# Identity products in TensorE's waits, and a load moved behind three stores, in a hybrid decoder block

### Which function is being tuned?

```python
h = rms_norm(x, g_mix_pre)
(gq, gk, gv, gz, ga, gb, nq, nkv, ngate, sq, sk, sv, merge_logits) = split(h @ w_in)
y_a = gated_deltanet(gq, gk, gv, gz, ga, gb, ...)          # chunks of 64, a scan over the state
y_b = native_sparse_attention(nq, nkv, ngate, ...)         # compressed, selected, window
y_c = stick_breaking_attention(sq, sk, sv)
merged = gate[0] * (y_a @ w_br_gdn) + gate[1] * (y_b @ w_br_nsa) + gate[2] * (y_c @ w_br_sb)
x = x + rms_norm(merged @ w_out, g_mix_post)
x = x + rms_norm(square(relu(rms_norm(x, g_ff_pre) @ w_ff1)) @ w_ff2, g_ff_post)
```

### What does the change do?

A helper issues products of a 128x128 tile with itself, into PSUM that nothing reads: of the identity, or, at the start, of a tile of zeros that VectorE sets first. It is called at nine places on TensorE: at the start of the projections (24 products), ahead of the query columns (18), around the turn of the seventh tile of x (8 and 12), in the delta rule ahead of the fourth preparation tile (8) and of the first token turn (18), at the start of attention (26), and in the merge ahead of the turns of `merged` (18) and of `h2` (22). In `sp_delta` the load of svraw was issued ahead of the store of piece 9; it is now issued behind the store of piece 11.

```diff
--- before.py
+++ after.py
@@ -202,6 +202,11 @@
         overd = lambda ap: ap.unsqueeze(2).to_broadcast([P, GH, P])
 
 
+        def keep_busy(dst, n, src=ident[:]):
+
+            for _ in range(n):
+                nc.tensor.matmul(dst, src, src, start=True, stop=True)
+
         w_loaded = [sem("w_loaded0"), sem("w_loaded1")]
         w_high, w_split, tile_done = sem("w_high"), sem("w_split"), sem("tile_done")
         tile_evac = [sem("tile_evac0"), sem("tile_evac1")]
@@ -313,6 +318,7 @@
         XQ = P + CONV - 1
         xq = at("xq", 205.5, [GH, XQ])
         cw_in = at("cw_in", 192.5, [P])
+        zeros, zeros_set = at("zeros", 193.5, [P]), sem("zeros_set")
         normg = at("normg", 193, [GD])
         NCW = CONV * 3 * GH
         abn = scal(24, 256).rearrange("p (t c) -> p t c", c=32)
@@ -388,18 +394,24 @@
             own_tokens(bank, own_raw[OWN_BUF[u]]).then_inc(own_done, 1)
 
         def pe_proj(pe):
+            spare = PS[:, 7, 0:P]
+            pe.wait_ge(zeros_set, 1)
+            keep_busy(spare, 24, zeros[:])
             pe.wait_ge(consts_in, 32)
             pe_turn_x(pe, 0)
             pe_turn_x(pe, 1)
             pe.wait_ge(cw_loaded, 16)
             nc.tensor.transpose(PS[:, 5, 448:448 + NCW], cw_in[0:NCW, :], ident[0:NCW, 0:NCW]).then_inc(cw_tr, 1)
+            keep_busy(spare, 18)
             pe_own_q(pe)
             pe_turn_x(pe, 2)
             pe_turn_x(pe, 3)
             pe_own(pe, U_GZ, 6)
             pe_turn_x(pe, 4)
             pe_turn_x(pe, 5)
+            keep_busy(spare, 8)
             pe_turn_x(pe, 6)
+            keep_busy(spare, 12)
             pe_own(pe, U_NQ, 7)
             pe_turn_x(pe, 7)
             pe_own(pe, U_SQ, 4)
@@ -544,6 +556,7 @@
                                                   op0=ALU.mult, op1=ALU.add)
 
         def dve_proj(dve):
+            nc.vector.memset(zeros[:], 0.0).then_inc(zeros_set, 1)
             nc.vector.memset(eps_t, EPS).then_inc(eps_set, 1)
             dve_norm(dve)
 
@@ -685,6 +698,13 @@
             if n == PER_JOB - 1:
                 last.then_inc(half_done, 1)
 
+        def idle_slices(pe, i, n):
+
+            j, part = divmod(i, PER_JOB)
+            done = j if part else j - 1
+            pe.wait_ge(half_evac, done)
+            keep_busy(PS[:, 6 + (1 - j % 2 if part else j % 2), 0:P], n)
+
         def act_halves(act, lo, hi):
 
             for j in range(lo // PER_JOB, hi // PER_JOB):
@@ -753,13 +773,13 @@
             for piece in range(2 * AHEAD_IN, NST + AHEAD_IN):
                 if piece < NST:
                     piece_in(piece)
-                if piece == NST - 1:
+                piece_out(piece - AHEAD_IN)
+                if piece - AHEAD_IN == NST - 3:
 
                     GP.wait(sp, PAIRS - 1, "tokB")
                     for i in range(2):
                         sp.wait_ge(stored[i], 16 * (S_KC // 2))
                     sp.dma_start(svraw[:], staged[S_SV:S_SV + 4].rearrange("m p t -> p m t")).then_inc(sb_in, 16)
-                piece_out(piece - AHEAD_IN)
             GP.wait(sp, PAIRS - 1, "csB")
             for m in (0, 2):
                 sp.dma_start(skT[:, m:m + 2], staged[S_SK + m:S_SK + m + 2].rearrange("m p t -> p m t")).then_inc(
@@ -791,6 +811,8 @@
             for t in range(TB):
                 ab, x = t % 2, "AB"[t % 2]
                 s = slice(t * P, (t + 1) * P)
+                if t == 3:
+                    idle_slices(pe, slices_before(f"pre{t}"), 8)
                 if t >= 2:
                     PV.wait(pe, t // 2 - 1, "a" + x)
                 turn(bank(ab, 0), gcs[:, t].unsqueeze(2).to_broadcast([P, GH, P]))
@@ -827,6 +849,7 @@
                 if q:
                     GV.wait(pe, q - 1, "sB")
                 else:
+                    idle_slices(pe, slices_before("0tokA"), 18)
                     PV.wait(pe, PAIRS - 1, "aB")
                 for ab, x in enumerate("AB"):
                     t = 2 * q + ab
@@ -1482,7 +1505,9 @@
             SB.done("out", last)
 
         def pe_attn(pe):
+            spare = PS[:, 7, 384:512]
             pe.wait_ge(neg_in, 16)
+            keep_busy(spare, 26)
             for h in range(TURNS):
                 s, odd = divmod(h, 2)
                 u = h - N0
@@ -1708,6 +1733,7 @@
                 for half in range(2):
                     product(2 * b + half, y_hi[b], y_lo[b], 2 * b + half)
 
+            keep_busy(PS[:, 7, 0:P], 18)
             for half in range(2):
                 pe.wait_ge(m_ok, half + 1)
                 turn(pair(3), merged, all8[4 * half:4 * half + 4]).then_inc(m_turned, 1)
@@ -1715,6 +1741,7 @@
                 pe.wait_ge(m_low, q + 1)
                 for half in range(2):
                     product(half, m_hi, m_lo, 2 * E_OUT + 2 * q + half, 4 * q, q == 0, q == 1)
+            keep_busy(PS[:, 4, 0:P], 22)
             for half in range(2):
                 pe.wait_ge(h2_ok, half + 1)
                 turn(pair(1), h2, all8[4 * half:4 * half + 4]).then_inc(h2_turned, 1)
```

### Where does the old version spend its time?

How to read it: one execution, slowest core, us unless ns; L and a number is a source line. 1 busy time by engine, 2 the same in 40 slices (tenths; PEclk the granted TensorE clock), 3 DMA queues, 4 the chain that set the end, 5 groups by cost and what they waited for, 6 DMA issues and landing times.

```text
span 782.3 us, 9792 instructions; the slowest of 8 cores (771.5 to 782.3 us)
## 1 busy us (share of the span) xinstructions
PE 690.2 (88%) x4055; PEld 529.8 (68%) x4055; DVE 438.2 (56%) x599; ACT 283.2 (36%) x365; POOL 95.0 (12%) x56
## 2 busy tenths in 40 slices
PE   2859999999786999999969679799899986699996
PEld 1736888887675787887858445466476775488885
DVE  2433155366896523252413177876865358789984
ACT  3432115234111212112121323456432294677772
POOL 0011323232111113121110000010400000000000
PEclk9969999999898999999979789899999998799999
DMA  9492011010123121121040593522114089599990
GB/s 254 160 284 106 27 54 58 28 54 28 59 62 81 59 64 55 55 79 58 4 186 18 171 344 107 215 81 78 58 54 161 2 275 340 216 295 338 342 341 27
DMA packets 31068, 103.28 MB, mean 132 GB/s; under 512 B 12416, under 2 KB 13104, under 8 KB 24880
## 3 DMA queue, kind: packets, MB, share of 16 engines
q1 hardware_dynamic: 31024, 102.65, 39.7%
HBM read 94.65 MB, written 8.00 MB: 131 GB/s over the span
## 4 chain that ended last, share of the span: by engine, by line
PE 76%; DVE 13%; DMA 6%; ACT 2%; issue 2%; SPq 0%; PEldq 0%; DVEq 0%; PEld 0%; ACTq 0%
PE PS L683 15%; PE PS L1701 13%; PE PS L244 13%; PE PS L1146 6%; PE PS L779 5%; PE PS L1445 3%; PE PS L1423 3%; PE PS L452 2%; PE PS L1480 2%; PE PS L784 2%; DMA own_raw<-in_w_own 2%; PE PS L1431 2%; DMA staged<-staging 1%; PE PS L379 1%; PE PS L810 1%
## 5 line engine op out<-in xcount | busy, mean ns | idle before, releaser
L1687 DVE TENSOR_TENSOR late_lo<-ring,late_hi 128x2048 fp32r<-128x2048 f32 x41 | 93.5, 2289 | 10.8 <-ACT late_hi L1683 10.7
L683 PE MATMUL PS<-hT_hi,w_hi 128*128 128x512 f32 (+1 forms) x224 | 89.9, 401 | 0.0
L683 PE MATMUL PS<-hT_hi,w_lo 128*128 128x512 f32 (+1 forms) x224 | 89.7, 400 | 0.0
L683 PE MATMUL PS<-hT_lo,w_hi 128*128 128x512 f32 (+1 forms) x224 | 89.6, 400 | 0.0
L1683 ACT ACTIVATE late_hi<-ring 128x2048 fp32r<-128x2048 f32 x41 | 78.3, 1915 | 17.7 <-PE PS L1701 15.9
L229 POOL CAST w_hi<-w_raw 128x1024 fp32r<-128x1024 f32 x23 | 24.2, 1054 | 322.8 <-PE PS L683 182.0
L231 POOL TENSOR_TENSOR w_lo<-w_raw,w_hi 128x1024 fp32r<-128x1024 f32 x23 | 59.3, 2579 | 1.8
L1146 PE MATMUL PS<-gate_raw,h_own 128*128 128x512 f32 x96 | 49.1, 639 | 0.8 <-ACT gates L1162 0.8
L683 PEld LDWEIGHTS PS<-hT_hi,w_hi 128*128 128x128 f32 x224 | 43.1, 193 | 7.8
L683 PEld LDWEIGHTS PS<-hT_hi,w_lo 128*128 128x128 f32 x224 | 42.9, 192 | 7.9
L683 PEld LDWEIGHTS PS<-hT_lo,w_hi 128*128 128x128 f32 x224 | 42.8, 191 | 7.8
(11 more groups left out here) (316 smaller groups left out, 1334.7 us busy)
## 6 DMA issues: line engine op xcount, KB each, us to landing
ring<-in_w_own SPq DMA_DIRECT2D x42, 1024.0 KB, 9.6
gate_raw<-in_w_own SPq DMA_DIRECT2D x24, 512.0 KB, 7.5
w_raw<-in_w_ctx SPq DMA_DIRECT2D x23, 512.0 KB, 3.4
own_raw<-in_w_own SPq DMA_DIRECT2D x4, 2048.0 KB, 14.0
staged<-staging SPq DMA_DIRECT2D x12, 512.0 KB, 4.6
xin<-in_x SPq DMA_DIRECT2D x8, 512.0 KB, 6.1
svraw<-staged SPq DMA_DIRECT2D x1, 2048.0 KB, 10.2
skT<-staged SPq DMA_DIRECT2D x2, 1024.0 KB, 8.0
```

The costliest lines, as they stand in the source:

```text
L683: last = nc.tensor.matmul(PS[:, 6 + half, s.start - 512 * half:512], w[b][:, k, :], r[:, k, s], start=(n == 0), stop=(n == PER_JOB - 1))
L1687: nc.vector.tensor_tensor(late_lo[i % NSPLIT][:], ring[i % NRAW][:], late_hi[i % NSPLIT][:].bitcast(F32), ALU.subtract).then_inc(late_low, 1)
```

### What were the times without the change?

| what | before |
|---|---|
| time, median of 3 runs | 793.02 us (792.44 to 793.06) |
| span of the profiled execution, slowest core (core 6) | 782.3 us |
| TensorE (PE) busy | 690.2 us, 88% |
| VectorE (DVE) busy | 438.2 us, 56% |
| ScalarE (ACT) busy | 283.2 us, 36% |
| GpSimd (POOL) busy | 95.0 us, 12% |
| chain that ended last | PE 76%, DVE 13%, DMA 6%, ACT 2% |
| mean granted clock of the cores | 0.943 to 0.954 |
| PE in 40 slices of the span | 2859999999786999999969679799899986699996 |
| PEclk in the same slices | 9969999999898999999979789799899999998799 |

### What was expected?

TensorE, busy 88% of the span, was taken to bound the kernel where the change acts. From 793 us, 10 for the moved load and 8 for the identity products came off: 775 us, range 767 to 785.

### What happened to the run time?

New time over old: 0.9833, so faster.

The kernel went from 793.04 us (median of 4 runs, 792.44 to 793.58) to 780.58 us (4 runs, 777.68 to 781.55). The ratio is 0.9833, with a 95% interval of 0.981 to 0.9856: 12.5 us less.

A forecast was written before the change was run, and what follows sets the result against it.

The forecast's parts named there:

- A load ahead of a store holds a staging buffer, and ScalarE's X comes late: Delta rule, svraw load ahead of piece 9's store: moving it saves 7 us of wait and about 3 of half clock.
- A product is about 0.22 us, and costs nothing where the wait outlasts it: All filler places on TensorE: 18 products take 4.0 us, 22 take 4.8, 26 take 5.7, free inside longer waits.
- The products save 8 us: Identity products at all places: together 11 us from higher clock, of which 8 were counted because some is lost.
- the projections gave 2.2 us: Projections: the fillers there were to save perhaps 2 us at the own columns.
- the wait for AO: Delta rule, first token turn: fillers in this 6.1 us wait were to save near 2 us.
- the wait for skT: Start of attention: fillers in this 6.8 us wait save near 2 us; 26 products may overrun by half a microsecond.
- merged gave 1.4 of 2: Merge, turns of merged: fillers in this 5.6 us wait were to save near 2 us.
- h 1.9 of 3: Merge, wait for h of 6.9 us: fillers save near 3 us with the turns; 48 products take 13.33 against 10.91.
- the 8 products at the fourth preparation tile: Delta rule preparation: they stand where hardly a wait is seen, in a stretch VectorE sets; no size of their own.
- The other side: Fillers overrun or bring the clock down, and the moved load delays last stores and skT by 7 us: 796 us; slower 0.04.
- The base of the sum: Whole kernel: the 793 us from which the forecast subtracted its two savings.

### Why was the prediction right, and where its sizes were off?

The forecast was 775 us: 10 us for the moved load and 8 us for the identity products. 780.58 us were measured, inside the range of 767 to 785. The direction and the main mechanism were right, and both sizes too large.

**The main cause** of the 12.5 us is the moved load: SyncE no longer stands 22 us ahead of the store of piece 9, so ScalarE gets its staging buffer in time and TensorE's wait of 7.0 us for X is gone. With the load moved and nothing else changed the kernel took 786.57 us against 793.57, and on another chip 786.33 against 793.97: 7.0 to 7.6 us. All the products alone gave 3.9 us (793.57 to 789.72), and on top of the move 5.7 us (786.33 to 780.65).

The stretches of the traces show where. Each is the time between the first products named, in us, the median over the eight cores, worked out from the traces; the move alone and the change are from one chip, the kernel before, traced once more, from another; medians of stretches do not add up exactly:

| stretch | before, once more | move alone | change |
|---|---|---|---|
| start to first projection product | 66.5 | 65.6 | 63.4 |
| third to fourth preparation tile | 5.4 | 5.6 | 7.0 |
| first token turn to first U product | 8.9 | 9.0 | 8.2 |
| fourth pair's ZC turn to its U products | 8.8 | 2.1 | 2.1 |
| from there to the products of AO | 15.0 | 12.7 | 12.7 |
| last delta product to first skT product | 8.0 | 8.1 | 8.7 |
| from there to the first turn of svraw | 4.3 | 4.3 | 2.2 |
| turn of merged to its last product | 14.6 | 14.6 | 13.2 |
| turn of h to the first down product | 23.1 | 23.0 | 21.2 |
| start to first product of the MLP | 677.6 | 668.2 | 664.8 |

**A load ahead of a store holds a staging buffer, and ScalarE's X comes late: 7 us, and 3 us for the half clock behind.** The chain and the remedy are right, and the size nearly: 6.7 us of the wait and 2.3 us of the clock left the traces, 9.0 together. But the forecast read the store's 11.05 us to landing as the delay, and that is the smaller part of it. Piece 9 was complete at 363.16 us and its store was issued at 389.04: SyncE stood at the load, which waits for the token turns that end at 388.58. With the load moved and nothing else changed, the store went at 366.74 and landed in 5.09 us, and ScalarE's copy of piece 11 came at 389.72 instead of 400.16. An estimate from these rows: issued at 366.5, the store would have landed by 377.6 even at 11.05 us, in time; issued at 389.04, it would have landed at 394.1 even at 5.09 us, still too late. So the wait ahead of the load is what did the harm, and the slower landing added to it. No run took the wait or the load away alone.

Little was given back up to the MLP (9.4 us). The timed medians have 7.0 and 7.6, and the time is that of the slowest core: the mean of the eight cores fell by 8.3 and 8.6 us. What holds the last 1 us isn't settled.

**A product is about 0.22 us, and costs nothing where the wait outlasts it.** Right: 26 took 6.07 us, 8 took 1.95, and the waits for AO, merged and h shrank by their length. In the trace of before the token turn came at 242.88 behind a wait of 6.13 us and at the lower of TensorE's two clocks, 1.2 GHz; after, behind 2.13 us and at the upper, 2.4 GHz. The first row of each is the one to compare, 1.97 us for 8 instructions against 1.09 (first the kernel before, then after):

```profile
242.88 1.97 PE L784 MATMUL PS<-ident,cT 128*128 128x128 f32 x8 [6.13 <-DVE AO L950]
245.07 1.70 PE L784 MATMUL PS<-ident,cT 128*128 128x128 f32 x8
```

```profile
241.10 1.09 PE L804 MATMUL PS<-ident,cT 128*128 128x128 f32 x8 [2.13 <-DVE AO L973]
242.27 1.04 PE L804 MATMUL PS<-ident,cT 128*128 128x128 f32 x8
```

**The products save 8 us.** This is the step that was mis-sized; they save 3.9 to 5.7. The clock did what it should: with the move alone a core spent 73.4 us at half clock (mean of eight), with the products 38.8. But those 35 us less at half clock are only 3.4 us less up to the MLP. Half of them, 17 us, fell in time when TensorE stood idle, and in part of the rest VectorE or a DMA probably came last, which no run separates:
- the projections gave 2.2 us in the trace and 1.8 us timed, as forecast (2 us);
- the wait for AO gave 0.8 us of 2 here, and up to 1.6 in other traces of the change (from the first token turn to the first U product 9.0 us without, 8.2 and 7.4 with them); what holds the rest wasn't tried;
- the wait for skT gave 2.1 us at the turns of svraw and cost 0.6 us of overrun, as forecast, 1.5 net of 2;
- merged gave 1.4 of 2 and h 1.9 of 3; without these 40 products the kernel took 781.79 us, against 780.65 for all of them on another chip;
- the 8 products at the fourth preparation tile cost 2 us (with them left out the kernel took 802.02 us against 804.68 on the same chip, in ranges that overlap). The prediction saw that they stand in hardly a wait, but took VectorE's pace there as a cover. The wait for the fifth tile behind them stayed as it was (1.14 and 1.13 us), so VectorE's work moved with TensorE's: the step grew from 5.4 to 7.4 us, and the first token turn came 2.0 us later;
- on the faster die the MLP took 97.5 us with the change against 94.9 us with the move alone, on one chip, with a granted clock of 0.81 for 50 us of it against 15; what brings that is open.

**The other side: products overrun, or bring the clock down, 796 us.** Priced as a small chance. On the chip of the result it did not come. On another the change took 804.68 us against 795.03 for the kernel before, with a granted clock of 0.81 through the projections of four cores (128.7 us at a mean of 0.80, against 110.4 at 0.98 on another core). All 14 timed executions of the change there, with and without the 8 products at the fourth preparation tile, have a core above 798 us, against 4 of 11 of the kernel before. So on that chip the change meets such long executions more often; the pairs of cores that kept their clock were 13 us ahead of those of before. What in the change brings it is open: with the products of the projections left out, two cores on a third chip still had 0.81 for 20 and 24 us from nearly the same point on, and there before and the move alone had one far slower execution each (826.45 and 830.34 us).

**The base of the sum.** The 793 us held a stretch that the first page of before did not show: profiled once more, at a span of 791.7 us, the kernel before takes 103 us for the MLP's 416 products on one die, not 93, with a granted clock of 0.81 for 77 us. The change does not take this away; in the first profile of the changed kernel it is 97 to 102 us. By the Trainium skill, "TensorE: Matmul & The Clock Gate", section "Seeing it yourself", a peak-current limit takes a whole die to 13/16 of the clock, 1.95 GHz. The level agrees with the 0.81 of these traces; the extent doesn't: in one execution cores 2 and 3 had it from 26 us on for over 100 us, while 0 and 1 of the same die had none before 669 us.

### What carries over to other kernels?

In SyncE's program, which issues in order, a load that nothing needs yet should stand behind every store whose buffer is wanted soon, above all when the load itself waits for something. Look for an engine whose copy waits for a DMA, compare when that DMA could have been issued with when it was (363 against 389 us here), and see what stood just ahead of it. Filler work for the clock belongs only where the wait outlasts it and where TensorE, not VectorE or a DMA, comes last behind it; half-clock time is not lost time until the stretch behind is shown to be TensorE's. And one page is one execution: check its span against the timed runs before building a sum on it (782.3 against 793 us here).

### What did the runs show of the hardware?

There is a third level of the granted clock, 0.81, between the two of 1.2 and 2.4 GHz. It came in stretches of up to 149 us, with the same kernel on some cores and not on others. It goes by pairs: in the change on the second chip cores 2 and 3 had it from 26 and from 647 us on, cores 6 and 7 from 26 and from 695 us on, and cores 0, 1, 4 and 5 only from 669 to 673 us on. So two pairs of one die differ. The price is read from equal work: the MLP's products take 93.0 us without it (first page of before), 95 us with 15 us of 0.81, and 103 us with 77 us of it. And the same change took 12.5 and 13.3 us off on two chips and stood 9.7 us above before on another, where its trace shows this clock in the projections; before has no profile there, but its spans passed 798 us in 4 executions of 11, those of the changed kernels in all 14.

A DMA's time to landing differed with what was issued just ahead of it: the same 512 KB store took 11.05 us behind the 2 MB load, and 5.09 us behind a load of 512 KB.
